# Projections ahead of the delta rule's walk on TensorE: one change of instruction order in an eight-core decoder layer

## What was changed

On TensorE, inside each slot, the block with the walk's products is moved from ahead of the pass's projections to behind them. The conv group's projections, the inverse's step and the transpose follow as before. The other engines' programs, all waits and all operands are unchanged.

```diff
                 for b in range(-2, 17):
                     for j in range(24):
 
-                        n, t, h = b, j // 3, b % 8
-                        if 0 <= n <= 15 and j % 3 == 0:
-                            ...
-                            e.matmul(out=psb[2][:, 0:128], lhsT=kTile(n, t), rhs=Sb[:, h, :], start=True, stop=True).then_inc(s_kq, 1)
-                            ...
-                        if 0 <= n <= 15 and j % 3 == 1:
-                            e.wait_ge(s_rb, bt_no(n, t))
-                            ...
-                        if 0 <= n <= 15 and j % 3 == 2:
-                            e.wait_ge(s_ub, bt_no(n, t))
-                            e.matmul(out=psb[2][:, 256:384], lhsT=kv[n % 2][:, t, 0, :], rhs=ubf[:], start=True, stop=True).then_inc(s_sm, 1)
-                            ...
-
                         for c, k0, k1 in P_MM.get((b, j), []):
                             ...
                             if k1 == 15:
                                 ins.then_inc(s_pj, 1)
+
+                        n, t, h = b, j // 3, b % 8
+                        if 0 <= n <= 15 and j % 3 == 0:
+                            ...
+                            e.matmul(out=psb[2][:, 0:128], lhsT=kTile(n, t), rhs=Sb[:, h, :], start=True, stop=True).then_inc(s_kq, 1)
+                            ...
+                        if 0 <= n <= 15 and j % 3 == 1:
+                            e.wait_ge(s_rb, bt_no(n, t))
+                            ...
+                        if 0 <= n <= 15 and j % 3 == 2:
+                            e.wait_ge(s_ub, bt_no(n, t))
+                            e.matmul(out=psb[2][:, 256:384], lhsT=kv[n % 2][:, t, 0, :], rhs=ubf[:], start=True, stop=True).then_inc(s_sm, 1)
+                            ...
 
                         for c, jj, x, k0, k1 in C_MM.get(slot(b, j), []):
```

More of the change, by code:

```diff
@@ L597, in _ @@
                     for j in range(24):
-                        n, t, h = b, j // 3, b % 8
-                        if 0 <= n <= 15 and j % 3 == 0:
-                            if bt_no(n, t) > 1:
-                                e.wait_ge(s_sb, bt_no(n, t) - 1)
-                            else:
-                                e.wait_ge(s_init, 4)
-                            e.matmul(out=psb[2][:, 0:128], lhsT=kTile(n, t), rhs=Sb[:, h, :], start=True, stop=True).then_inc(s_kq, 1)
-                            if n >= 8:
-                                if t % 2 == 0 and pair_no(n, t // 2) > 2:
-                                    e.wait_ge(s_mx, pair_no(n, t // 2) - 2)
-                                e.matmul(out=psb[3 + t // 2 % 2][:, 128 * (t % 2):128 * (t % 2) + 128], lhsT=qTile(n, t), rhs=Sb[:, h, :], start=True, stop=True)
-                        if 0 <= n <= 15 and j % 3 == 1:
-                            e.wait_ge(s_rb, bt_no(n, t))
-                            if t == 0:
-                                e.wait_ge(s_aS, A_ACT[n, "X"])
-                                e.wait_ge(s_aD, A_DVE[n, "Y5"])
-                            e.matmul(out=psb[2][0:64, 128:256], lhsT=X11[n % 2][:, t, :], rhs=rbf[0:64, :], start=True, stop=True)
-                            e.matmul(out=psb[2][64:128, 128:256], lhsT=XD[n % 2][:, t, :], rhs=rbf[:], start=True, stop=True).then_inc(s_um, 1)
-                        if 0 <= n <= 15 and j % 3 == 2:
-                            e.wait_ge(s_ub, bt_no(n, t))
-                            e.matmul(out=psb[2][:, 256:384], lhsT=kv[n % 2][:, t, 0, :], rhs=ubf[:], start=True, stop=True).then_inc(s_sm, 1)
[L621 to L626, removed]
                         for c, k0, k1 in P_MM.get((b, j), []):
@@ L655, in _ @@
                                 ins.then_inc(s_pj, 1)
+                        n, t, h = b, j // 3, b % 8
+                        if 0 <= n <= 15 and j % 3 == 0:
+                            if bt_no(n, t) > 1:
+                                e.wait_ge(s_sb, bt_no(n, t) - 1)
+                            else:
+                                e.wait_ge(s_init, 4)
+                            e.matmul(out=psb[2][:, 0:128], lhsT=kTile(n, t), rhs=Sb[:, h, :], start=True, stop=True).then_inc(s_kq, 1)
+                            if n >= 8:
+                                if t % 2 == 0 and pair_no(n, t // 2) > 2:
+                                    e.wait_ge(s_mx, pair_no(n, t // 2) - 2)
+                                e.matmul(out=psb[3 + t // 2 % 2][:, 128 * (t % 2):128 * (t % 2) + 128], lhsT=qTile(n, t), rhs=Sb[:, h, :], start=True, stop=True)
+                        if 0 <= n <= 15 and j % 3 == 1:
+                            e.wait_ge(s_rb, bt_no(n, t))
+                            if t == 0:
+                                e.wait_ge(s_aS, A_ACT[n, "X"])
+                                e.wait_ge(s_aD, A_DVE[n, "Y5"])
+                            e.matmul(out=psb[2][0:64, 128:256], lhsT=X11[n % 2][:, t, :], rhs=rbf[0:64, :], start=True, stop=True)
+                            e.matmul(out=psb[2][64:128, 128:256], lhsT=XD[n % 2][:, t, :], rhs=rbf[:], start=True, stop=True).then_inc(s_um, 1)
+                        if 0 <= n <= 15 and j % 3 == 2:
+                            e.wait_ge(s_ub, bt_no(n, t))
+                            e.matmul(out=psb[2][:, 256:384], lhsT=kv[n % 2][:, t, 0, :], rhs=ubf[:], start=True, stop=True).then_inc(s_sm, 1)
+                            if n >= 8:
+                                if t == 0:
+                                    e.wait_ge(s_aD, A_DVE[n, "aq"])
+                                ins = e.matmul(out=psb[3 + t // 2 % 2][:, 256 + 128 * (t % 2):384 + 128 * (t % 2)], lhsT=aq[n % 2][:, t, :], rhs=ubf[:], start=True, stop=True)
+                                if t % 2:
+                                    ins.then_inc(s_om, 1)
                         for c, jj, x, k0, k1 in C_MM.get(slot(b, j), []):
```

## The computation

```python
proj = jnp.einsum("bld,de->ble", x, w_in)
...
qkv_c, qkv_state = causal_dwconv(qkv, qkv_prev, qkv_conv_w)      # width 4
qkv_c = jax.nn.silu(qkv_c)
q, k, v = jnp.split(qkv_c, 3, axis=-1)
...
# gated_delta_rule, chunk-wise
m = jnp.where(strict, jnp.einsum("bnhik,bnhjk->bnhij", kb, k) * decay, 0.0)
tinv = lax.linalg.triangular_solve(eye + m, ...)                 # the inverse
...
def step(s, xs):                                                 # the walk over the blocks
    u = u0_c - jnp.einsum("bhck,bhkv->bhcv", w_c, s)
    o = jnp.einsum("bhck,bhkv->bhcv", qd_c, s) + jnp.einsum("bhij,bhjv->bhiv", aqk_c, u)
    s = s * gl_c + jnp.einsum("bhck,bhcv->bhkv", kd_c, u)
    return s, o
```

## The kernel as it stood

| what | value |
|---|---|
| time, median of 3 runs | 1384.05 us (1382.73 to 1384.38) |
| profiled execution's own time | 1383.44 us |
| its span, slowest core | 1381.7 us (cores: 1369.1 to 1381.7) |
| TensorE matmuls busy | 1089.1 us (79%) |
| VectorE busy | 873.2 us (63%) |
| ScalarE busy | 569.0 us (41%) |
| GpSimd busy | 614.4 us (44%) |
| 540 to 860 us: TensorE, VectorE, ScalarE busy | 254.03, 235.91, 141.51 us |

### Its profile

One profiled execution on the slowest core, in us unless ns is written; L12 is line 12 of the kernel. 1 busy time (PEld: TensorE's weight loads), 2 busy tenths in 40 slices (PEclk: granted clock), 3 DMA queues, 4 the chain that ended last, 5 costly groups with the idle time before them and its releaser, 6 DMA issues. The chain is left out here.

```text
span 1381.7 us, 32687 instructions; the slowest of 8 cores (1369.1 to 1381.7 us)
## 1 busy us (share of the span) xinstructions
PE 1089.1 (79%) x11242; PEld 648.0 (47%) x11260; DVE 873.2 (63%) x1616; ACT 569.0 (41%) x1228; POOL 614.4 (44%) x663
## 2 busy tenths in 40 slices
PE   1677877887888798877788888888966888599994
PEld 0445554553554465444455555555654444244442
DVE  0245478778868857787867667675452365447777
ACT  0334543443444345433444444544432355233333
POOL 3032167767756825646532424325232001346653
PEclk9678996996896999999999999999988899799998
DMA  9961230140131133112122222313256948966763
GB/s 143 159 101 17 54 49 17 24 65 16 23 57 26 33 51 58 36 32 38 32 40 40 43 39 47 66 33 51 50 97 116 157 75 145 200 202 241 240 218 114
DMA packets 56064, 112.15 MB, mean 81 GB/s; under 512 B 21072, under 2 KB 35792, under 8 KB 53072
## 3 DMA queue, kind: packets, MB, share of 16 engines
q0 software_dynamic: 23712, 66.79, 29.9%
q1 hardware_dynamic: 32192, 43.28, 10.0%
HBM read 156.38 MB, written 21.07 MB: 128 GB/s over the span
## 5 line engine op out<-in xcount | busy, mean ns | idle before, releaser
L653 PE MATMUL ps<-t 128*128 128x345 bf16 (+3 forms) x2496 | 505.3, 347 | 68.5 <-DMA t<-xp 34.0
L653 PEld LDWEIGHTS ps<-t 128*128 128x128 bf16 x2496 | 235.3, 103 | 217.8 <-issue 78.6
L1093 DVE SCALAR_TENSOR_TENSOR t<-ps,t 128x342 f32<-128x342 f32 (+1 forms) x360 | 204.7, 569 | 83.3 <-ACT t L863 68.4
L1145 DVE SCALAR_TENSOR_TENSOR t<-t 128x1024 f32<-128x1024 f32 x120 | 162.4, 1354 | 4.7
L210 POOL DMA_DIRECT2D t<-w_blk x76 | 46.1, 607 | 253.9 <-PE ps L653 167.6
L1582 PE MATMUL ps<-t 128*128 128x512 bf16 x558 | 130.7, 387 | 5.8 <-DVE t L1767 4.2
L871 ACT CAST t<-t 128x128 bf16<-128x128 f32 x128 | 38.2, 298 | 207.4 <-DVE t L1017 207.2
L1269 POOL TENSOR_TENSOR t<-t 128x342 bf16<-128x342 bf16 (+1 forms) x72 | 58.5, 813 | 140.4 <-ACT t L887 137.0
L1289 POOL TENSOR_SCALAR t<-t 128x128 f32<-128x128 f32 x120 | 110.4, 920 | 13.1 <-POOL t L1291 11.4
L1017 DVE SCALAR_TENSOR_TENSOR t<-t,ps 128x128 f32<-128x128 f32 x128 | 44.0, 344 | 97.7 <-PE ps L620 96.8
L868 ACT ACTIVATE t<-ps,t 128x128 bf16<-128x128 f32 x128 | 47.0, 368 | 142.0 <-PE ps L617 142.0
(11 more groups left out here) (254 smaller groups left out, 2018.6 us busy)
## 6 DMA issues: line engine op xcount, KB each, us to landing
t<-w_blk POOLq DMA_DIRECT2D x76, 512.0 KB, 6.0
t<-xres SPq DMA_DIRECT2D x18, 512.0 KB, 4.6
t<-sdelta SPq DMA_DIRECT2D x16, 512.0 KB, 6.5
odelta_s<-t SPq DMA_DIRECT2D x16, 512.0 KB, 4.0
y<-t SPq DMA_DIRECT2D x8, 1024.0 KB, 4.2
t<-w_out POOLq DMA_DIRECT2D x3, 2048.0 KB, 28.6
t<-xo POOLq DMA_DIRECT2D x2, 2364.0 KB, 65.9
t<-ck POOLq DMA_DIRECT2D x4, 1024.0 KB, 9.8
```

The source lines that it names most:

```text
L653: ins = e.matmul(out=psb[ci % 2][:, 0:n_], lhsT=wt(w)[:, k, :], rhs=m[:, k, c0:c0 + n_], start=k == 0, stop=k == 15)
L1093: ins = e.scalar_tensor_tensor(out=av[:, 0:w], in0=bk[:, q:q + w], scalar=pv[:, PV_QW + 4 * fc + q:PV_QW + 4 * fc + q + 1], in1=av[:, 0:w] ...
L1145: o.inc(e.scalar_tensor_tensor(out=hv, in0=src, scalar=cw, in1=hv, op0=ALU.mult, op1=ALU.add))
```

## On the chip

Slower: a run takes 13.8% more time than it did.

| | before | after |
|---|---|---|
| median of the comparison (10 runs each) | 1383.81 us | 1573.81 us |
| profiled execution, span of the slowest core | 1381.7 us | 1568.1 us |
| TensorE matmuls busy, x11242 in both | 1089.1 us | 1163.1 us |
| span less that busy time: TensorE idle | 292.6 us | 405.0 us |
| granted clock, that core | 0.902 | 0.855 |

The ratio is 1.138, 95% interval 1.1349 to 1.1412. In some executions (one of the changed kernel at 1595.76 us, and three of the four of the first experiment) the cores of one die ran longer at a lower granted clock; they are left out of every ratio. The span grew by 186.4 us: 112.4 us in which TensorE did nothing, and 74.0 us by which the same matmuls were busy longer.

The account below looks back on a forecast made before the run. TensorE, busiest in the walk's stage, was taken to be stretched by waits for ScalarE's and VectorE's copies and products. Terms 32 + 45 - 11 + 8 + 30 - 20 gave +84 us; predicted 1465 us, range 1410 to 1525.

Parts of the forecast that it names:

- the sum: Waits on TensorE in the walk's stage, added up as 32 + 45 - 11 + 8 + 30 - 20 = +84 us.
- the transposes' term: At L792, some 23 transposes wait for the normalised output 1.4 us longer each: +32 us.
- The inverse's first products behind ScalarE's copies (L756): At L756, some 41 waits for L913 grow 1.1 us each: 45 us, less 11 where a transpose shares the slot.
- The inverse's second wait, on VectorE (L1073): A new wait of VectorE's last fused step of the inverse adds about 8 us.
- Bank of a new chunk (L1093): A chunk's first projection, waiting for its bank, loses the walk's product ahead of it: some 30 times 1 us.
- The walk's own wait for the state's copy: Waits at L605 (25.6 us) shrink by perhaps 20 us, as added idle time gives the state's copy more room.
- The way out that was named: VectorE's backlog times the answers and later projections fill the walk's waits at L605: near 1372 us; faster given 6%.

Follow-up runs that it names:

- the first experiment: The changed kernel with the evictions of the inverse's steps ahead of the answer to the walk's product on ScalarE and VectorE; 1453.22 us in the one execution left.

## Afterwards

### Why the prediction was wrong: the direction held, the size did not

The forecast was 1465 us, from a sum of +84 us on 1384 us (which gives 1468 us); measured were 1573.81 us, 190 us slower.

**Main cause.** On TensorE a block of four or eight projections used to run between the walk's product and the inverse's step or the transpose of the same slot. VectorE and ScalarE work through a slot in order and answer the product first, so everything that TensorE wants from them next is late when the product is late, and the block no longer fills that time: the inverse's first products waited 81.3 us instead of 44.6, and a new chunk of projections waited 77.3 us instead of 32.8 for its PSUM bank. With TensorE in the changed order, but with VectorE and ScalarE making the inverse's evictions, the bank's third step and the normalised output ahead of that answer, the kernel took 1413.59 us: 160 of the 190 us came back. (The third step is the last fused multiply-add on a projected chunk, which frees the bank.) The same reordering with TensorE's old order gave 1393.11 us against 1385.55, so it is no gain of its own. The prediction named this mechanism, and the runs bear it out.

**The step that failed: the sum held idle time only.** The sum was added up at the durations of before, as though each matmul would stay as fast; the lower clock was a term of nothing, with no reason given. TensorE's 11242 recorded matmuls were busy 1163.1 us instead of 1089.1, 74.0 us that no term stood for. In passes 8 to 15 the granted clock fell from 0.97 to 0.85 and their matmul time rose from 381.9 to 441.5 us. After one wait of 2.23 us eight projections of 345 columns ran at a grant of 0.50 and took 2.47 us, where they take 1.34 us at full clock. That the waits brought the clock down was shown by adding matmuls that nothing reads inside them: the clock of these passes rose to 0.90 and the kernel got shorter, a ratio of 1.116 instead of 1.138. The trace of before could have warned: in the early passes, whose clock was 0.86, a block of eight took as long there too.

```profile
435.71 2.47 PE L653 MATMUL ps<-t 128*128 128x345 bf16 x8
```

**The terms of the idle time.** They were forecast at 84 us and came to 112.4 us. That they lie this near is in part luck: the transposes' term was 24 us too high, while 57 us were missing in others.

- Transposes: forecast +32 us, as 23 of them waited and each would lose a block of 1.4 us. Measured +7.8 us. In passes 10 and 11 two of the four transposes waited 1.2 us longer (0.93 to 2.11, 1.30 to 2.48), the third went from 0.90 to 0.79 us, and the fourth waited in neither kernel; in passes 12 and 13 the second of these, too, hardly changed (1.30 to 1.33 and 1.31). That a wait exists does not say that the moved product times it.
- The inverse's first products behind ScalarE's copies (L756): forecast +34 us (45 less 11 for shared slots). Measured +36.7 us, 44.6 to 81.3.
- The inverse's second wait, on VectorE (L1073): forecast +8 us, measured 0.5 to 8.7 us.
- Waits left out: the same copies ahead of L769 (1.1 to 18.0 us, +16.9), the first inverse round L747 (5.7 to 12.1, +6.4) and the transposes of keys and values L721 (7.4 to 14.1, +6.7). Together +30.0 us. The argument held for every step of the inverse, and the sum took two of them.
- Bank of a new chunk (L1093): forecast +30 us, measured +44.5 us, 32.8 to 77.3. With the third fused step moved ahead of the answer it was still 62.4 us, so that step's place explains only a part. With the same VectorE and ScalarE programs and TensorE's old order it was 14.3 us, so the rest comes with TensorE's order; by which step was not tested.
- The walk's own wait for the state's copy: forecast to shrink by 20 us, measured 26.1 to 15.8 us, 10.3 less.

**The way out that was named** (VectorE's backlog times the answers, 1372 us) had no part: VectorE's waits for the walk's state product rose from 96.8 to 232.4 us, so VectorE had even less of a backlog than before (waits in us, times, longest):

```profile
DVE t L1017 <- PE ps L620: 96.8, 64, 4.7
...
DVE t L1017 <- PE ps L649: 232.4, 103, 6.5
```

What stays open is the last 30 us, between 1413.59 and 1384. The bank waits there are 29.6 us above those of before, the largest of the waits that are left, but not the whole account: the walk's wait for the state's copy is 14.6 us above, the waits of the inverse's first products and of the transposes are 18.6 and 4.4 us below, and the matmuls were busy 14.9 us longer. No run took the bank waits away with TensorE in the changed order.

### What to carry to other kernels

When two engines pass work back and forth in a fixed slot order, look at what stands behind a product on the engine that answers it: work that other engines need soon queues behind the answer, and an independent block on TensorE belongs after the product, not ahead of it, even if the distance from product to product stays the same. Where a change adds many waits to TensorE (here of 2 to 3 us), add the price of the matmuls that follow at the lower clock, read from blocks in the trace of before that already ran at it. If the order on TensorE can't be kept, putting the urgent evictions ahead of the answer gives most of it back (here 160 of 190 us). Where the product comes early the same reordering only moves waits about: it cost 0.5% here.

### What the runs showed of the hardware

- Work that serves nothing made the kernel shorter: 456 extra matmuls in TensorE's waits took the ratio to before from 1.138 to 1.116, through the granted clock.
- The waits just ahead of a lower clock were short, and their length does not settle it: after the same 2.23 us of idling a block of eight projections took 1.34 us twice, 1.70 us once and 2.47 us three times. One of those of 2.47 us, at 807.89 us, ran at a granted clock of 0.50 behind a stretch at 0.99.
